# A two-block network on one core: value slabs and the last five slabs of each mixing part in seven-product form

**Profiler page.** One profiled execution on the slowest core, in us unless ns is written; L12 is line 12 of the kernel. 1 busy time (PEld: TensorE's weight loads), 2 busy tenths in 40 slices (PEclk: granted clock), 3 DMA queues, 4 the chain that ended last, 5 costly groups with the idle time before them and its releaser, 6 DMA issues.

```text
span 2877.5 us, 41244 instructions
## 1 busy us (share of the span) xinstructions
PE 2455.6 (85%) x18223; PEld 1830.4 (64%) x18223; DVE 991.8 (34%) x1900; ACT 489.1 (17%) x1053; POOL 151.7 (5%) x274
## 2 busy tenths in 40 slices
PE   7989988666656656565999999999999999999999
PEld 4666774212111221111999867899999996788999
DVE  2555532000000000000755542245565644331655
ACT  4344421000000000000210135211011012440200
POOL 0364410000000000000000000000000000000000
PEclk9989988787877787778999999999999999999999
DMA  7534439999999999999445334345454434334443
GB/s 253 154 104 125 133 135 405 426 426 428 427 427 428 427 428 427 428 428 421 166 148 190 116 105 152 141 147 176 162 175 159 179 119 153 125 118 147 171 144 126
DMA packets 209215, 686.90 MB, mean 239 GB/s; under 512 B 36588, under 2 KB 73869, under 8 KB 183437
## 3 DMA queue, kind: packets, MB, share of 16 engines
q1 hardware_dynamic: 204685, 683.74, 61.5%
q10 hardware_dynamic: 4352, 0.53, 0.1%
HBM read 680.04 MB, written 4.19 MB: 238 GB/s over the span
## 4 chain that ended last, share of the span: by engine, by line
PE 63%; DMA 30%; DVE 2%; ACT 2%; POOL 1%; SPq 1%; issue 1%; ACTq 0%; DVEq 0%
PE bank L1801 17%; PE bank L1849 9%; PE bank L1949 8%; DMA slab_ring_more<-in_moe_w_up 8%; DMA slab_ring<-in_moe_w_up 7%; DMA slab_ring_more<-in_moe_w_down 7%; DMA slab_ring<-in_moe_w_down 5%; PE bank L381 4%; PE bank L1783 4%; PE bank L1872 3%; PE bank L1768 2%; PE bank L1374 2%; PE bank L1892 2%; DMA slab_ring_more<-in_moe_w_gate 1%; PE bank L2012 1%; DMA slab_ring<-in_w_mod 1%
## 5 line engine op out<-in xcount | busy, mean ns | idle before, releaser
L1374 PE MATMUL bank<-slab_ring,chosen_xT 128*32 128x512 f32 x1248 | 206.4, 799 | 124.9 <-DMA slab_ring<-in_moe_w_up 69.0
L1801 PE MATMUL bank<-slab_ring 128*128 128x128 f32 x2560 | 299.0, 275 | 0.4 <-ACT lru_gelu L2088 0.4
L1801 PEld LDWEIGHTS bank<-slab_ring 128*128 128x128 f32 x2560 | 292.3, 192 | 0.5 <-issue 0.5
L1949 PE MATMUL bank<-layer_uT,slab_ring 128*128 128x256 f32 x1024 | 237.1, 386 | 0.0
L1801 PE MATMUL bank<-layer_uT,slab_ring 128*128 128x128 f32 x1920 | 227.5, 275 | 0.0
L1801 PEld LDWEIGHTS bank<-layer_uT,slab_ring 128*128 128x128 f32 x1920 | 221.1, 192 | 0.2
L1374 PEld LDWEIGHTS bank<-slab_ring,chosen_xT 128*32 128x32 f32 x1248 | 39.7, 129 | 280.1 <-DMA slab_ring<-in_moe_w_up 112.4
L1949 PEld LDWEIGHTS bank<-layer_uT,slab_ring 128*128 128x128 f32 x1024 | 192.3, 192 | 32.5 <-issue 8.0
L1374 PE MATMUL bank<-slab_ring_more,chosen_xT 128*32 128x512 f32 x800 | 137.0, 820 | 87.1 <-DMA slab_ring_more<-in_moe_w_up 43.9
L1531 DVE TENSOR_TENSOR beaten_then_hidden<-bank,beaten_then_hidden 128x512 f32<-128x512 f32 x16 | 11.1, 691 | 560.9 <-PE bank L1374 560.9
L1849 PE MATMUL bank<-slab_ring 128*128 128x128 f32 x1408 | 165.7, 275 | 0.0
(11 more groups left out here) (411 smaller groups left out, 3214.5 us busy)
## 6 DMA issues: line engine op xcount, KB each, us to landing
slab_ring<-in_w_up SPq DMA_DIRECT2D x44, 2048.0 KB, 8.0
slab_ring<-in_moe_w_up SPq DMA_DIRECT2D x39, 2048.0 KB, 46.1
slab_ring<-in_moe_w_gate SPq DMA_DIRECT2D x39, 2048.0 KB, 45.3
slab_ring<-in_moe_w_down SPq DMA_DIRECT2D x38, 2048.0 KB, 45.8
slab_ring<-in_w_in SPq DMA_DIRECT2D x28, 2048.0 KB, 8.1
slab_ring_more<-in_moe_w_down SPq DMA_DIRECT2D x26, 2048.0 KB, 46.9
slab_ring_more<-in_moe_w_gate SPq DMA_DIRECT2D x25, 2048.0 KB, 45.3
slab_ring_more<-in_moe_w_up SPq DMA_DIRECT2D x25, 2048.0 KB, 46.0
```

The source lines that it names most:

```text
L1374: ins = nc.tensor.matmul(out[32 * c:32 * c + 32, 0:cols], x, slot_of((q * EXPERT_SLABS + i) % NRE).rearrange("p (k n) -> p k n", k=2 if co ...
L1801: i = nc.tensor.matmul(out[:, j * P:(j + 1) * P], a[:, k, j * P:(j + 1) * P], x[:, k, :], start=(start and j == 0 and k == 0), stop=(k == ...
L1949: i = nc.tensor.matmul(ps[banks[j // 2]][:, (j % 2) * T:(j % 2 + 1) * T], w[:, k * 512 + j * P:k * 512 + (j + 1) * P], x[:, k, :], start=( ...
```

**Old kernel.**

| what | value |
|---|---|
| time, median of 3 runs | 2877.56 us (2875.8 to 2878.1) |
| profiled execution, own time | 2879.33 us |
| its span in the trace | 2877.5 us |
| TensorE busy | 2455.6 us (85%) |
| VectorE busy | 991.8 us (34%) |
| ScalarE busy | 489.1 us (17%) |
| HBM read | 680.04 MB, 238 GB/s over the span |

**Reference program.**

```python
for l in range(2):
    x = x + 0.5 * swiglu_ffn(rms_norm(x, g_ffn1[l]), w_up1[l], w_down1[l])
    h = rms_norm(x, g_mix[l])
    z = h @ w_in[l]                      # q, k, v, forget, two RG-LRU inputs, gates
    v = z[..., OFF_V:OFF_F].reshape(bsz, seq, 16, 64)
    ...
    y_lru = (gelu(z_lg) * hr) @ w_lru_out[l]      # 1024 x 1024
    o = forgetting_attention(q, k, v, f_logit, g_q[l], g_k[l])
    y_attn = o @ w_attn_out[l]                    # 1024 x 1024
    m = gate_lru * y_lru + gate_attn * y_attn
    x = x + m @ w_o[l]                            # 1024 x 1024
    x = x + 0.5 * swiglu_ffn(rms_norm(x, g_ffn2[l]), w_up2[l], w_down2[l])
```

**Modification.** Both sets of slabs take the seven-product form. With a slab cut into A11, A21, A12, A22 (four chunks of rows by 256 columns) and the activations into B11, B12, B21, B22 (four chunks by 128 tokens), VectorE forms S1 = A21 + A22, S2 = S1 - A11, S3 = A11 - A21, S4 = A12 - S2 and T1 = B12 - B11, T2 = B22 - T1, T3 = B22 - B12, T4 = B21 - T2. TensorE issues P1, P5, P2, P6, P7, P3, P4 in that order, P1, P6, P7 and P4 added up in one bank X, P5 and P3 in a bank Y, P2 alone in Z. For the value slabs the tokens stay stationary and 256 weight columns are streamed; in the tail the weights stay stationary and 128 tokens are streamed. ScalarE copies X after P1, Y after P5 and X after P6, and VectorE adds its parts, multiplies by the gates, or adds to the residual. The weight sums of the first value slab stand between the norms of the keys. `link`, `take`, `used`, `sums_of_x` and `two` are helpers that were there before. Semaphore counts and index helpers changed accordingly; the diff is cut to its core.

```diff
+    TAIL = 5
+    TAIL_BANKS = ((2, 3, 4), (5, 6, 7), (0, 1, 2), (3, 4, 5), (6, 7, 2))
+    TAIL_CHUNK = (4, 0, 4, 0, 4)
+    W_P1, W_P5, W_P2, W_P6, W_P7, W_P3 = range(1, 7)
+    K_P1, K_P5, K_U2 = range(1, 4)
+    J_21 = 4
+    tail_x = (gl, oT, oT, xr, xr)
+    tail_xsum = [(xsum, [r[:].rearrange("p k (h t) -> p (k h) t", h=2)[:, 4 * i:4 * i + 4, :] for i in range(4)], xsum)[set_] for set_ in (0, 1, 1, 2, 2)]
+    tail_set = (0, 1, 1, 2, 2)
+    tail_kept = [[spare[2][:, 2048 + 1024 * par + 256 * i:2048 + 1024 * par + 256 * (i + 1)].rearrange("p (j t) -> p j t", j=2) for i in range(3)] for par in range(2)]
+    V_BANKS = ((0, 1, 7), (2, 3, 7))
...
-                w = take()
-                for t in range(NT):
-                    if s == 0:
-                        qk_sums(6 + t)
-                    pe.wait_ge(ly.sem["qk_norm"], ly.value(l, "qk_norm", 5 + 2 * s + t))
-                    for k in range(KC):
-                        i = nc.tensor.matmul(ps[2 * s + t][:, :], uT[:, k, t * P:(t + 1) * P], w[:, k * 512:(k + 1) * 512], start=(k == 0), stop=(k == KC - 1))
-                    if t == 0:
-                        i.then_inc(ly.next("v_ps"), 1)
-                used(i)
+                w = take().rearrange("p (k n) -> p k n", k=KC)
+                S1, S2, S3, S4 = wsum[s]
+                T1, T2, T3, T4 = xsum
+                X, Y, Z = (ps[b][:, 0:T] for b in V_BANKS[s])
+                def product(out, x, a, start=False):
+                    for k in range(4):
+                        i = nc.tensor.matmul(out, x[:, k, :], a[:, k, :], start=(start and k == 0), stop=(k == 3), skip_group_check=True)
+                    return i
+                def summed(event):
+                    pe.wait_ge(ly.sem["wsums"], ly.value(l, "wsums", v_wsum_at(s, event)))
+                    pe.wait_ge(ly.sem["xsums"], ly.value(l, "xsums", v_xsum_at(event)))
+                def copied(event):
+                    pe.wait_ge(ly.sem["up_copy"], ly.value(l, "up_copy", v_copied_at(s, event)))
+                if s == 0:
+                    qk_sums(6)
+                pe.wait_ge(ly.sem["qk_norm"], ly.value(l, "qk_norm", 5 + 2 * s))
+                product(X, uT[:, 0:4, 0:P], w[:, 0:4, 0:256], start=True).then_inc(ly.next("up_ps"), 1)
+                if s == 0:
+                    qk_sums(7)
+                pe.wait_ge(ly.sem["qk_norm"], ly.value(l, "qk_norm", 6 + 2 * s))
+                summed(1)
+                product(Y, T1, S1, start=True).then_inc(ly.next("up_ps"), 1)
+                if s:
+                    pe.wait_ge(ly.sem["joined"], ly.value(l, "joined", v_joined_at(0, J_11)))
+                product(Z, uT[:, 4:8, 0:P], w[:, 4:8, 0:256], start=True).then_inc(ly.next("up_ps"), 1)
+                summed(2)
+                copied(K_P1)
+                product(X, T2, S2).then_inc(ly.next("up_ps"), 1)
+                summed(3)
+                copied(K_U2)
+                product(X, T3, S3).then_inc(ly.next("up_ps"), 1)
+                summed(4)
+                copied(K_P5)
+                product(Y, uT[:, 4:8, P:], S4).then_inc(ly.next("up_ps"), 1)
+                pe.wait_ge(ly.sem["joined"], ly.value(l, "joined", v_joined_at(s, J_22)))
+                used(product(X, T4, w[:, 4:8, 256:512]))
...
-            used(columns(gl, lambda b: 2 + b, "yl_ps", lambda b: pe.wait_ge(ly.sem["gate"], ly.value(l, "gate", 7 + b))))
-            for s in range(2):
-                if s == 0:
-                    pe.wait_ge(ly.sem["pT"], ly.value(l, "pT", 16))
-                    pe.wait_ge(ly.sem["o_out"], ly.value(l, "o_out", 8))
-                used(columns(oT, lambda b, s=s: 4 + 2 * s + b, "ya_ps", lambda b: None))
-            w = take()
-            for k in range(KC):
-                if k % 2 == 0:
-                    pe.wait_ge(ly.sem["m"], ly.value(l, "m", k // 2 + 1))
-                    if k == 0:
-                        pe.wait_ge(ly.sem["ml"], ly.value(l, "ml", 2))
-                for j in range(4):
-                    i = nc.tensor.matmul(ps[j // 2][:, (j % 2) * T:(j % 2 + 1) * T], w[:, k * 512 + j * P:k * 512 + (j + 1) * P], xr[:, k, :],
-                                         start=(j % 2 == 0 and k == 0), stop=(k == KC - 1), skip_group_check=True)
-                    if k == KC - 1 and j == 1:
-                        i.then_inc(ly.next("wo_ps"), 1)
-            used(i)
-            used(columns(xr, lambda b: 2 + b, "wo_ps", lambda b: None))
+            def tail_slab(v):
+                w = take().rearrange("p (k n) -> p k n", k=KC)
+                S1, S2, S3, S4 = wsum[v % 2]
+                T1, T2, T3, T4 = tail_xsum[v]
+                x = tail_x[v]
+                X, Y, Z = (ps[b][:, 0:T] for b in TAIL_BANKS[v])
+                def product(out, a, b, start=False):
+                    for j in range(2):
+                        for k in range(4):
+                            i = nc.tensor.matmul(out[:, j * P:(j + 1) * P], a[:, k, j * P:(j + 1) * P], b[:, k, :],
+                                                 start=(start and j == 0 and k == 0), stop=(k == 3), skip_group_check=True)
+                    return i
+                def summed(from_w, from_x):
+                    pe.wait_ge(ly.sem["wsums"], ly.value(l, "wsums", tail_wsum_at(v, from_w)))
+                    pe.wait_ge(ly.sem["xsums"], ly.value(l, "xsums", tail_xsum_at(tail_set[v], from_x)))
+                def copied(event):
+                    pe.wait_ge(ly.sem["up_copy"], ly.value(l, "up_copy", tail_copied_at(v, event)))
+                product(X, w[:, 0:4, 0:256], x[:, 0:4, 0:P], start=True).then_inc(ly.next("up_ps"), 1)
+                summed(1, 1)
+                product(Y, S1, T1, start=True).then_inc(ly.next("up_ps"), 1)
+                if v == 3:
+                    pe.wait_ge(ly.sem["m"], ly.value(l, "m", 8))
+                product(Z, w[:, 4:8, 0:256], x[:, 4:8, 0:P], start=True).then_inc(ly.next("up_ps"), 1)
+                summed(2, 2)
+                copied(K_P1)
+                product(X, S2, T2).then_inc(ly.next("up_ps"), 1)
+                summed(3, 3)
+                copied(K_U2)
+                product(X, S3, T3).then_inc(ly.next("up_ps"), 1)
+                summed(4, 4)
+                product(Y, S4, x[:, 4:8, P:]).then_inc(ly.next("up_ps"), 1)
+                pe.wait_ge(ly.sem["joined"], ly.value(l, "joined", tail_joined_at(v, J_22)))
+                used(product(X, w[:, 4:8, 256:512], T4))
+            pe.wait_ge(ly.sem["gate"], ly.value(l, "gate", 8))
+            pe.wait_ge(ly.sem["s_masked"], ly.value(l, "s_masked", 8))
+            tail_slab(0)
+            pe.wait_ge(ly.sem["pT"], ly.value(l, "pT", 16))
+            pe.wait_ge(ly.sem["o_out"], ly.value(l, "o_out", 8))
+            tail_slab(1)
+            pe.wait_ge(ly.sem["ml"], ly.value(l, "ml", 2))
+            pe.wait_ge(ly.sem["joined"], ly.value(l, "joined", tail_joined_at(0, J_21)))
+            tail_slab(2)
+            pe.wait_ge(ly.sem["joined"], ly.value(l, "joined", tail_joined_at(1, J_21)))
+            pe.wait_ge(ly.sem["m"], ly.value(l, "m", 4))
+            tail_slab(3)
+            pe.wait_ge(ly.sem["joined"], ly.value(l, "joined", tail_joined_at(2, J_21)))
+            tail_slab(4)
...
+            def v_copied(s, which):
+                dst = tail_kept[s % 2][which]
+                made, bank = ((W_P1, 0), (W_P6, 0), (W_P5, 1))[which]
+                act.wait_ge(ly.sem["up_ps"], ly.value(l, "up_ps", v_up_at(s, made)))
+                nc.scalar.activation(dst.rearrange("p j t -> p (j t)"), ps[V_BANKS[s][bank]][:, 0:T], ACT.Copy).then_inc(ly.next("up_copy"), 1)
+            def v_last(s):
+                act.wait_ge(env.slab_free, through(l, S_V + s))
+                nc.scalar.activation(v_quarter(s, 1, 0), ps[V_BANKS[s][0]][:, 0:T], ACT.Copy).then_inc(ly.next("v_out"), 1)
             qk_root(6)
+            v_copied(0, 0)
+            v_copied(0, 2)
             qk_root(7)
+            v_copied(0, 1)
             act.wait_ge(ly.sem["f_in"], ly.value(l, "f_in", 1))
             for n, (f, s, b) in enumerate(((ACT.Abs, 1.0, 0.0), (ACT.Exp, -1.0, 0.0), (ACT.Ln, 1.0, 1.0))):
                 src = fg[0:AH, 0, :] if n == 0 else fg[0:AH, 1, :]
                 nc.scalar.activation(fg[0:AH, 1, :], src, f, scale=s, bias=b).then_inc(ly.next("f_act"), 1)
                 act.wait_ge(ly.sem["f_act"], ly.value(l, "f_act", n + 1))
-            for b in range(4):
-                act.wait_ge(*bank_of_run(l, "v_ps", b, S_V))
-                nc.scalar.activation(vtok[:, b % 2, (b // 2) * 512:(b // 2 + 1) * 512], ps[b][:, :], ACT.Copy).then_inc(ly.next("v_out"), 1)
+            v_last(0)
+            v_copied(1, 0)
+            v_copied(1, 2)
+            v_copied(1, 1)
+            v_last(1)
...
+            for v in range(TAIL):
+                p1, u2, p5 = tail_kept[v % 2]
+                X, Y = (two(ps[b][:, 0:T]) for b in TAIL_BANKS[v][0:2])
```

(192 more changed lines are left out.)

**Outcome.** Change in run time: -0.30%.

The changed kernel takes 2868.57 us (median of 7 runs, 2862.95 to 2872.06), the kernel before 2877.56 us (7 runs, 2875.24 to 2880.08): ratio 0.9970, 95% interval 0.9960 to 0.9979, so 9.0 us less and the interval is 6 to 11.5 us. Run again on a second chip it took 2866.01 us against 2877.12 us, ratio 0.9960 (0.9947 to 0.9972). In the page, TensorE is busy 2420.9 us instead of 2455.6 us, VectorE 1096.8 instead of 991.8 us, ScalarE 500.5 instead of 489.1 us; the span of the profiled execution is 2861.1 us.

What follows compares the result with a forecast made beforehand. TensorE, running back to back through the value slabs and last five slabs of a mixing part, was taken to set the end. 20 us of matrix work less 10.5 and 2.6 us gave about 7 us faster, 2870.8 us; range 2865 to 2878.

Steps and rivals of the forecast that it cites:

- Matrix work removed: Value and tail slabs: seven products for eight save 1.7 us four times and 1.3 us ten times, together 20 us.
- A wait between P6 and P7 in all 14 slabs: Sixth to seventh product, same bank: ScalarE's copy between them makes TensorE wait 0.75 us per slab, 10.5 us back.
- The first value slab of each layer: Copy behind a delayed square root: about 0.5 us more there, 0.8 us before the last product, 2.6 us in two layers.
- VectorE fits under TensorE: Tail slabs: VectorE's sums and joins, about 11 us, fit under 13 us; otherwise some 2900 us; chance of slower 0.07.
- The sum: Value and tail slabs together: 20 - 10.5 - 2.6, about 7 us faster, 2870.8 us.
- the weights to be in time and the clock to be full: Value and tail slabs: weights arrive in time at 2.4 GHz, so only TensorE's instruction time and new waits count.

**Why the prediction was right, and what it left out.**

The prediction was 7 us faster, 2870.8 us, range 2865 to 2878; measured were 2868.57 us, 9.0 us faster. The direction and the range held, and the mechanism in the value and tail slabs did. About 4 us of gain lie outside these slabs and had no term in the sum, and inside them two terms were off in opposite directions, so the closeness of the forecast is in part luck.

**The main cause.** The seven-product form takes an eighth of the streamed columns out of 14 slabs (4 value slabs, 10 tail slabs), on the one engine that ran without a gap there: 19.8 us of TensorE's time. Its new order gives 13.1 us of that back, 11.2 us of it in waits for ScalarE's copy between P6 and P7, the products issued fourth and fifth in each slab, 0.8 us per slab. Net, the value and tail slabs are 6.7 us shorter in the traces (1.64 and 5.06 us). With one late weight load moved away in both kernels, the second blocks were 1485.22 and 1478.51 us long, 6.71 us apart; the device times of these two kernels were 3.8 us apart (2870.41 and 2866.65 us), with an uncertainty of some 4 to 5 us, which leaves room for 6.7 us.

- *Matrix work removed, predicted 20 us.* It held: a product of 256 columns takes 1.73 us and one of 128 columns 1.79 us, as worked out from the profile before. Value slab 13.8 to 12.1 us, tail slab 13.8 to 12.5 us of pure issue. That the 128-column products cost more per column shows in these two durations. The Trainium skill, "TensorE: Matmul & The Clock Gate", Wait — 56ns, not 53.3ns?, puts a fixed cost of about 2.5 ns on each matmul at 2.4 GHz beside the time for its columns. As an estimate by that, two records of 128 columns should take about 2.5 ns more than one of 256; 1.787/16 and 1.727/8 us give 223.4 against 215.9 ns, 7.5 ns more, so the sign agrees and the size here is larger.
- *A wait between P6 and P7 in all 14 slabs, predicted 0.75 us each, 10.5 us.* The wait held and was a little larger: 0.73 us from issue to issue in the tail, 0.80 us for the slab as a whole, since the product behind starts 0.07 us late too; over 14 slabs 11.2 us. With P5 put between P6 and P7 the tail slabs took 12.51 us instead of 13.31 us and the kernel 2859.33 us instead of 2866.01 us. This shows what the order costs, where the sums and joins stay the same.
- *The first value slab of each layer, predicted 1.3 us more per layer, 2.6 us in all.* The mechanism was right, the size too large: the wait at P7 was 0.30 us longer than elsewhere in the first layer and hardly longer in the second, and the wait before the last product 0.60 us in both, with 0.1 us more on the product behind it. That is about 1.7 us in all. The value slabs gave 1.64 us where the prediction's terms give 1.3 us.
- *VectorE fits under TensorE, predicted against a time of about 2900 us.* It held: VectorE's joins hold TensorE for 0.9 us in all, in the value slabs, and in the kernel with P5 moved nothing holds the tail (in its first value slabs the join holds TensorE for 2.8 us). In a tail slab VectorE is busy for 8.7 us (43.61 us in the 66.54 us of five slabs), less than the 11 us forecast.
- *The sum, predicted 6.9 us in the touched slabs.* The traces give 6.7 us there. What is over comes from elsewhere: I took the weights to be in time and the clock to be full, which is so in the value and tail slabs, but not between them. One weight slab comes 1 to 2.4 us late behind two short ones, and in the kernel before the granted clock fell behind that wait in both layers (0.94 and 0.89 on the mean of some 30 us), which makes a group of 16 records take 5.4 us instead of 3.7. In the changed kernel it didn't fall. That stretch was 4.3 us shorter in the trace: 1.5 us by shorter waits for the slab, 2.8 us behind them. The kernel with only the value slabs changed took 4.3 us less than before (1.7 to 6.9 us), where its own slabs account for 1.64.

**What is shown and what stays open.** The 4.3 us hang on the late slab: with the wait gone, both kernels took 162.3 us there. Whether the change caused them is open. The clock fell in 3 of 4 passes with plain value slabs and in 1 of 8 with the new form, a late slab waited for in all; and waits of 2.4 us were seen only with plain value slabs (2.43 and 2.40 us, both in the second layer), where the load took 9.3 and 9.2 us instead of 7.7 to 8.1 us. The length of the wait doesn't settle the clock (2.40 us without a fall, 1.11 us with one). The Trainium skill, "TensorE: Matmul & The Clock Gate", What's actually happening, says that a hardware monitor of TensorE's activity sets the clock, that its window runs freely and doesn't start anew with the kernel, and that the point where the clock changes varies for that reason; the mixed outcomes above go with that but don't show it, as the changed kernel, traced twice unedited, had the same outcome both times. Which part of the value slabs' new timing would tip clock or load was not found, and it may be partly chance, since the clock was seen only in one profiled execution of each run. It can't be counted as a property of the seven-product form.

**What to carry to other kernels.**

When a chain of accumulations in one bank has to be copied out half-way, put a product on another bank behind the copy's source: one swap in the order of issue was worth 6.7 us of device time here (9.6 us in the slabs by the traces), as much as the whole change had brought in the slabs themselves. In a form that trades products for sums, add up the removed columns first, and then walk the new order of issue for each pair of neighbours that share a bank. Where the measured gain is more than the touched rows account for, compare the untouched stretches and the granted clock before crediting the change.

**What the hardware showed that I had not expected.**

A wait of 1.11 us of an engine that was otherwise busy was followed in the kernel before by a group that ran in part at a lower granted clock (16 records in 5.41 us against 3.72 us, 0.94 on the mean of the window), while in another kernel, with the tail slabs alone changed, a wait of 2.40 us was not (3.72 us). One late slab so costs between 1 us and about 4.6 us (stretches of 163.3 to 166.96 us against 162.3 us without it).
